# Third layer's projection: row and latent columns as three tiles of seven block products, two gate tiles in the same form with weight sums on GpSimd

## What was changed

Columns 1152 to 2687 (rows and latents) become three tiles of 512 columns, each taken as seven block products; columns 2688 to 2815 become a tile of 128 columns of eight products. The first two gate tiles also become seven block products. The sums of token blocks (`s1` to `s4`) are made by VectorE at the start of the stage; the weight sums (`t1` to `t4`) are made by VectorE for the row tiles and by GpSimd for the gate tiles; the results are put together by VectorE and ScalarE. The buffer `store` holds the sums, so expert tile 10 is loaded in the next stage. The stage is written out instead of going through `project`.

```diff
+    def make_on_vector(self, k, dve):
+        k.vchain(k.nc.vector.tensor_tensor(self.s1, self.tokens(k, 1, 0), self.tokens(k, 1, 1), ALU.add))
+        k.vchain(k.nc.vector.tensor_tensor(self.s2, self.s1, self.tokens(k, 0, 0), ALU.subtract))
+        k.nc.vector.tensor_tensor(self.s4, self.tokens(k, 0, 1), self.s2, ALU.subtract)
+        k.vchain(k.nc.vector.tensor_tensor(self.s3, self.tokens(k, 0, 0), self.tokens(k, 1, 0), ALU.subtract))
+        dve.sem_inc(k.vectors, 1)
+
+    def wait_made(self, k, engine):
+        if self.made:
+            engine.wait_ge(k.vectors, self.made)
+        else:
+            engine.wait_ge(k.pools, self.ready)
+
+    made = None
...
-                pe.wait_ge(k.pools, sums.ready)
+                sums.wait_made(k, pe)
...
+            self.vector_done(pe, i, "t2")
...
+    def first_end(self, k, dve, i):
         self.product_done(dve, i, "p2")
         self.copied(dve, i, "p1")
         self.combine(k, self.place_of(i, 0, 0), self.place_of(i, 0, 0), self.blocks(k, i, 1), ALU.add, "c11")
+
+    def later_sums(self, k, dve, i):
+        self.first_end(k, dve, i)
         self.vector_done(dve, i, "t2")
         self.combine(k, self.weights(k, i, 0, 0), self.weights(k, i, 0, 1), self.weights(k, i, 0, 0), ALU.subtract, "t3")
...
+class SevenGates(SevenFill):
+    POOL_SUMS = 4
+    def __init__(self, k, name, tiles, sums, earlier):
+        super().__init__(k, name, tiles, sums, earlier=earlier)
+        self.k, self.pools_before = k, k.count["pools"]
+        steps = [(i, step) for i in range(len(tiles)) for step in ("c11", "ends")]
+        self.place = {(0, "c11"): 1, (1, "c11"): 2, (0, "ends"): 3, (1, "ends"): 4}
+        assert len(self.place) == len(steps)
+    def weights_done(self, engine, i, step):
+        engine.wait_ge(self.k.pools, self.pools_before + self.POOL_SUMS * i + ("t1", "t2", "t3", "t4").index(step) + 1)
+    def vector_done(self, engine, i, name):
+        if name in ("c11", "ends"):
+            super().vector_done(engine, i, name)
+        else:
+            self.weights_done(engine, i, name)
+    def make_sums(self, k, pool):
+        def subtract(out, a, b):
+            k.nc.gpsimd.tensor_tensor(out, a, b, ALU.subtract).then_inc(k.pools, 1)
+        for i, (slot, before, _) in enumerate(self.tiles):
+            pool.wait_ge(k.w_landed[slot], 16 * (before + 1))
+            if i:
+                self.product_done(pool, i - 1, "p5")
+            subtract(self.t1, self.weights(k, i, 0, 1), self.weights(k, i, 0, 0))
+            self.weights_done(pool, i, "t1")
+            subtract(self.weights(k, i, 0, 1), self.weights(k, i, 1, 1), self.t1)
+            self.product_done(pool, i, "p2")
+            self.weights_done(pool, i, "t2")
+            subtract(self.weights(k, i, 0, 0), self.weights(k, i, 0, 1), self.weights(k, i, 0, 0))
+            subtract(self.weights(k, i, 1, 0), self.weights(k, i, 1, 0), self.weights(k, i, 0, 1))
...
+    part_m, part_q, part_k, part_keys, part_values = stream.parts
+    sums.made = v0 + 1
+    block = k.next_stage()
+    @block.sync
+    def _(sp):
+        k.wait_finished(sp, "tensor", "vector", "scalar", "gpsimd")
         sp.dma_start(mem[:, :, :], k.ins["mem_3"].rearrange("b (t p) d -> p (b t) d", p=P)).then_inc(mem_landed, 16)
+        issue(k, sp, rows.loads[2:])
         for d in range(2):
             sp.dma_start(lora[0:64, d, :], k.ins["rw_w2_3"][0, d]).then_inc(k.loads, 16)
             sp.dma_start(lora[64:128, d, :], k.ins["rw_a2_3"][0, d]).then_inc(k.loads, 16)
         sp.dma_start(s.g_w, k.ins["rw_g2_3"][0]).then_inc(k.loads, 16)
-        annex.load(sp, 10)
+        for part in stream.parts:
+            slot = part["first_slot"]
+            dst, src = stream.tile(part, 0, slot)
+            sp.wait_ge(k.tile_done[slot], part["start"][slot] + 1)
+            sp.dma_start(dst, src).then_inc(k.w_landed[slot], 16)
+        issue(k, sp, gates.loads)
+
+    @block.gpsimd
+    def _(pool):
+        gates.make_sums(k, pool)
...
+        k.achain(nc.scalar.activation(tmp6, tmp6, ACT.Ln, scale=float(2.0 ** 17)))
+        gates.copy_product(k, act, 0, "p1")
+        nc.scalar.activation(tmp6, tmp6, ACT.Exp, scale=-0.5, bias=k.const("ln_norm_scale")).then_inc(k.activations, 1)
+        nc.scalar.activation(decay, decay, ACT.Exp)
...
+        k.wait_finished(pe, "vector", "gpsimd")
+        seven(rows, 0)
+        k.wait_finished(pe, "scalar")
+        seven(rows, 1)
+        turn_memory(pe)
+        seven(rows, 2)
+        rows.vector_done(pe, 1, "ends")
+        eight(part_m)
+        rows.vector_done(pe, 2, "ends")
+        eight(part_q)
+        low_rank(slice(0, 64), 0)(pe)
+        eight(part_k)
+        low_rank(slice(64, 128), 1)(pe)
+        eight(part_keys)
+        eight(part_values)
+        bonus_and_norms(pe)
+        for i, part in enumerate((part_keys, part_values)):
+            pe.wait_ge(k.psum_free[part["first_slot"]], part["copied"][part["first_slot"]] + 2)
+            seven(gates, i)
+        k.finish(pe, "tensor")
...
+        rows.copy_product(k, act, 0, "p1")
+        memory_sums(act)
+        copy_others(rows, 0)
+        rows.copy_product(k, act, 1, "p1")
+        copy_others(rows, 1)
+        copy_memory(act)
+        rows.copy_product(k, act, 2, "p1")
+        copy_others(rows, 2)
+        copy(part_m)
+        latent(act)
+        copy(part_q)
+        sigmoids(w_log, "rw_w0_3", 0)(act)
+        copy(part_k)
+        sigmoids(b, "rw_a0_3", 1)(act)
+        copy(part_keys)
+        copy(part_values)
+        key_norms(act)
+        gates.copy_product(k, act, 0, "p3")
+        decays(act)
+        gates.copy_product(k, act, 0, "u2")
+        gates.copy_product(k, act, 1, "p1")
+        gates.copy_product(k, act, 1, "p3")
+        gates.sigmoid(k, act, 0)
+        gates.copy_product(k, act, 1, "u2")
...
+        rows.first_sums(k, dve, 0)
+        k.wait_finished(dve, "tensor", "scalar", "gpsimd")
+        sums.make_on_vector(k, dve)
+        rows.later_sums(k, dve, 0)
+        rows.first_sums(k, dve, 1)
         dve.wait_ge(mem_summed, 1)
         k.vchain(nc.vector.reciprocal(mem_root, mem_root))
         for t in range(TT):
             nc.vector.tensor_scalar(mem[:, t, :], mem[:, t, :], mem_root[:, t:t + 1], None, ALU.mult).then_inc(mem_normed, 1)
-        wait_copied(k, dve, rows)
+        rows.ends(k, dve, 0)
+        rows.later_sums(k, dve, 1)
+        rows.first_sums(k, dve, 2)
+        rows.ends(k, dve, 1)
+        rows.vector_done(dve, 1, "ends")
+        mix(6, 8, 0, 0)
+        k.vchain(shifted(0, 8, 0, 0))
+        rows.later_sums(k, dve, 2)
+        mix(6, 8, 1, 0)
+        k.vchain(shifted(0, 8, 1, 0))
+        rows.ends(k, dve, 2)
+        rows.vector_done(dve, 2, "ends")
         for d in range(2):
-            mix(6, 9, d, 0)
-            for n in range(9):
-                dst = (r, kt, v)[n // 3][:, 3 * d + n % 3, :]
-                last = nc.vector.scalar_tensor_tensor(out=dst[:, ::-1] if d else dst, in0=tmp[:, n, :], scalar=k.col("rw_mu_rkv_3", d * 9 + n),
-                                                      in1=k.chan[:, 6 + n, PAD:PAD + S], op0=ALU.mult, op1=ALU.add)
-            k.vchain(last)
-        wait_copied(k, dve, latent_rows)
-        for d in range(2):
-            mix(15, 1, d, 9 * d)
-            dst = lat[:, d, :]
-            last = nc.vector.scalar_tensor_tensor(out=dst[:, ::-1] if d else dst, in0=tmp[:, 9 * d, :], scalar=k.cols[:, 1, mu_w[1] + d:mu_w[1] + d + 1],
-                                                  in1=k.chan[:, 15, PAD:PAD + S], op0=ALU.mult, op1=ALU.add)
+            mix(14, 2, d, 2 * d)
+            shifted(8, 1, d, 2 * d)
+            last = shifted_latent(d, 2 * d + 1)
...
+        gates.first_end(k, dve, 0)
...
+        dve.sem_inc(k.vectors, 1)
+        gates.first_end(k, dve, 1)
         nc.vector.tensor_copy(s.decay_c.rearrange("p d j -> p (d j)"), L.rearrange("p d (j s) -> p (d j) s", s=64)[:, :, 63])
...
+        gates.ends(k, dve, 0)
+        gates.ends(k, dve, 1)
+        k.finish(dve, "vector")
...
-    between = {0: {"scalar": memory_sums},
-               1: {"tensor": turn_memory, "scalar": copy_memory},
-               2: {"scalar": latent},
-               3: {"tensor": low_rank(slice(0, 64), 0), "scalar": sigmoids(w_log, "rw_w0_3", 0)},
-               4: {"tensor": low_rank(slice(64, 128), 1), "scalar": sigmoids(b, "rw_a0_3", 1)},
-               6: {"tensor": sums, "scalar": decays}}
...
-        k.wait_finished(pe, "vector")
+        pe.wait_ge(k.vectors, v0)
...
+    @block.sync
+    def _(sp):
+        k.wait_finished(sp, "tensor", "vector")
+        annex.load(sp, 10)
+
     @block.scalar
     def _(act):
+        gates.sigmoid(k, act, 1)
...
-def third_layer_stream(k):
+def third_layer_parts(k, earlier):
     w, w_mem = k.ins["w_in_3"], k.ins["w_mem_kv_3"]
+    inner = k.chan[:, :, PAD:PAD + S]
+    sums = TokenSums(k)
```

(207 more changed lines are left out.)

## The program it belongs to

```python
def third_block(x, mem, ...):
    h = rms_norm_3(x, norm_mix_g[l])
    (na_q, na_k, na_v, p_r, p_k, p_v, lat_w, lat_a, lat_g, mem_q,
     gate_na, gate_rw, gate_mem) = split_columns(h @ w_in[l])
    # widths: 384 x 6, 64, 64, 128, 256, 1024 x 3
    y_na = neighborhood_attention(na_q, na_k, na_v, na_rpb[l])
    y_rw = rwkv7_bidirectional(p_r, p_k, p_v, lat_w, lat_a, lat_g, ...)
    y_mem = memory_attention(mem_q, rms_norm_3(mem, norm_mem_g[l]), w_mem_kv[l])
    merged = sigmoid(gate_na) * (y_na @ w_branch_na[l]) + ...
    x = x + merged @ w_out[l]
    x = x + expert_choice_ffn(rms_norm_3(x, norm_ffn_g[l]), ...)   # 16 experts
```

## Baseline

| | |
|---|---|
| median of the runs | 1972.57 us |
| the profiled execution: its own time, its span | 1972.56 us, 1970.8 us |
| TensorE (PE) busy | 1666.1 us, 85% of the span |
| VectorE (DVE) busy | 592.0 us, 30% |
| ScalarE (ACT) busy | 307.8 us, 16% |
| GpSimd (POOL) busy | 17.9 us, 1% |
| chain that ended last, by engine | PE 62%, DMA 35% |
| granted TensorE clock, mean | 0.917 |

### Profiler output for the unedited kernel

How to read it: one execution, slowest core, us unless ns; L and a number is a source line. 1 busy time by engine, 2 the same in 40 slices (tenths; PEclk the granted TensorE clock), 3 DMA queues, 4 the chain that set the end, 5 groups by cost and what they waited for, 6 DMA issues and landing times.

```text
span 1970.8 us, 27094 instructions
## 1 busy us (share of the span) xinstructions
PE 1666.1 (85%) x11952; PEld 1076.6 (55%) x11952; DVE 592.0 (30%) x1003; ACT 307.8 (16%) x605; POOL 17.9 (1%) x18
## 2 busy tenths in 40 slices
PE   7999999999999999999999966676766666666667
PEld 4988966898799558899885422222222222222222
DVE  2866622465555553365533000000000000000001
ACT  2140413342211122321411000000000000000001
POOL 2000001000000000000000000000000000000000
PEclk8999999999999999999999988877777787878889
DMA  9732280444295135303559999999999999999998
GB/s 316 255 132 87 86 299 25 150 171 169 86 336 169 64 115 196 128 2 83 185 211 395 429 432 432 430 434 430 435 430 432 432 430 434 430 434 430 432 433 339
DMA packets 109573, 558.60 MB, mean 283 GB/s; under 512 B 14312, under 2 KB 49197, under 8 KB 95789
## 3 DMA queue, kind: packets, MB, share of 16 engines
q1 hardware_dynamic: 108857, 556.09, 70.2%
q10 hardware_dynamic: 628, 1.20, 0.2%
HBM read 556.22 MB, written 1.05 MB: 283 GB/s over the span
## 4 chain that ended last, share of the span: by engine, by line
PE 62%; DMA 35%; ACT 1%; DVE 1%; issue 1%; SPq 0%; ACTq 0%; DVEq 0%
DMA ring<-in_w_exp_up 17%; DMA ring<-in_w_exp_down 16%; PE ps L393 9%; PE ps L2592 7%; PE ps L989 7%; PE ps L4353 6%; PE ps L878 4%; PE ps L565 4%; PE ps L4305 4%; PE ps L606 4%; PE ps L2838 3%; PE ps L3415 1%; PE ps L707 1%; DMA ring<-in_w_ada 1%; PE ps L986 1%
## 5 line engine op out<-in xcount | busy, mean ns | idle before, releaser
L4353 PE MATMUL ps<-ring,xn 128*32 128x512 f32 x1984 | 306.8, 773 | 167.5 <-DMA ring<-in_w_exp_up 113.6
L4353 PEld LDWEIGHTS ps<-ring,xn 128*32 128x32 f32 x1984 | 71.3, 137 | 361.1 <-issue 182.4
L4305 PE MATMUL ps<-ring,hT 128*32 128x512 f32 x960 | 146.5, 763 | 103.7 <-DMA ring<-in_w_exp_down 103.2
L4474 DVE TENSOR_TENSOR hT<-hT,ps 128x512 f32<-128x512 f32 x16 | 11.0, 688 | 564.0 <-PE ps L4353 564.0
L393 PE MATMUL ps<-hT,ring 128*128 128x256 f32 x752 | 163.9, 379 | 0.8 <-issue 0.8
L393 PEld LDWEIGHTS ps<-hT,ring 128*128 128x128 f32 x752 | 142.5, 190 | 21.6 <-issue 2.3
L4305 PEld LDWEIGHTS ps<-ring,hT 128*32 128x32 f32 x960 | 34.2, 134 | 205.0 <-DMA ring<-in_w_exp_down 118.6
L4166 PEld LDWEIGHTS ps<-xn,xs 128*128 128x128 f32 x512 | 62.0, 191 | 55.3 <-issue 54.7
L878 PE MATMUL ps<-hT,ring 128*128 128x256 f32 x384 | 91.6, 385 | 0.4 <-issue 0.3
L4478 DVE COPY xn<-ps 128x512 f32<-128x512 f32 x16 | 11.1, 691 | 239.6 <-PE ps L4305 239.6
L4412 ACT ACTIVATE hT<-ps 128x512 f32<-128x512 f32 x16 | 9.6, 597 | 447.1 <-PE ps L4353 447.1
(11 more groups left out here) (630 smaller groups left out, 2010.5 us busy)
## 6 DMA issues: line engine op xcount, KB each, us to landing
ring<-in_w_exp_gate SPq DMA_DIRECT2D x28, 4096.0 KB, 23.5
ring<-in_w_exp_up SPq DMA_DIRECT2D x28, 4096.0 KB, 25.3
ring<-in_w_exp_down SPq DMA_DIRECT2D x27, 4096.0 KB, 23.5
ring<-in_w_in SPq DMA_DIRECT2D x27, 2048.0 KB, 8.1
ring<-in_w_ffn_in SPq DMA_DIRECT2D x11, 2048.0 KB, 8.9
ring<-in_w_exp_gate SPq DMA_DIRECT2D x7, 2048.0 KB, 10.7
ring<-in_w_ffn_out SPq DMA_DIRECT2D x5, 2048.0 KB, 14.5
ring<-in_w_exp_up SPq DMA_DIRECT2D x5, 2048.0 KB, 13.9
```

Of the source, the lines that this page charges most:

```text
L4305: last = nc.tensor.matmul(k.ps[32 * i:32 * i + 32, Y + h, :], act_t[:, i, j, :], down_row(e, 2 * GATES + j, i, opening)[:, h * BANK:(h + 1 ...
L4353: last = nc.tensor.matmul(hidden_block(j, bank), xe[:, 2 * n + cc, :], hidden_columns(slot(e, q, EFF, opening)[:, cc, :], j), start=n == 0 ...
```

## Measured

Change in run time: +0.78%.

The changed kernel takes 1988.65 us (median of six runs, 1985.63 to 1993.06); the kernel before, beside it, 1972.21 us (1971.33 to 1972.90). The ratio is 1.0078, 95% interval 1.0067 to 1.0090: 16.4 us slower. The profiled execution took 1993.06 us with a span of 1991.3 us, the slowest of the six, so its stretches add up to 20.5 us more than the span before.

What follows compares the result with a forecast made beforehand. The prediction took TensorE to bound the changed stretch and summed 1972.6 - 7.2 (shorter tiles) + 3.2 (query tile wait) + 0.4 (late gate sum) = 1969.0 us, 8 times in 10 between 1965.6 and 1973.5 us.

Steps and rivals of the forecast that it cites:

- the forecast gain: Whole kernel: from 1972.6 to 1969.0 us; faster by over 0.2% was given 0.42, within 0.2% 0.47.
- TensorE is the limit in this stage: Changed stretch, 734.85 to 856.66 us: TensorE's rows follow almost without a gap, so its own work and new waits count.
- 1.4 us less for each of five tiles: Row and gate tiles: seven products take 12.5 us a tile instead of 13.9 us, 7.2 us less for five.
- A wait of 3.2 us for the query tile: Behind the 128-column tile: TensorE waits about 3.2 us for a 1536 KB load, taken to need 6.7 us.
- The first-block sum of the second gate tile arrives about when it is needed, 0.4 us lost: Second gate tile: VectorE's sum comes behind four products of 1.76 us each and ScalarE's copies, costing 0.4 us.
- The hand-over to the next stage costs little: End of the changed stage: passing to the next stage costs little; no size was given.
- The prediction's own way to a slower kernel, 1984 us: Gate tiles: GpSimd's subtractions at 5 us each make TensorE wait some 15 us; slower overall was given 0.11.
- The sum of 1969.0 us: Whole kernel: 1972.6 - 7.2 (shorter tiles) + 3.2 (query tile wait) + 0.4 (late gate sum) = 1969.0 us.

## Afterwards

### Why the prediction was wrong

The forecast was 1969.0 us; the kernel took 1988.65 us, where the kernel before took 1972.21 us.

**The main cause.** GpSimd and VectorE slowed each other while both combined tensors that lie in SBUF. VectorE's products of 1536 columns took 3.0 to 3.9 us instead of 1.75 us beside GpSimd's weight subtractions, the sum that TensorE needed in the second gate tile came 27.4 us after the start of the gate tiles (19.1 us with the subtractions cut, as below), and TensorE waited 8.05 us and then ran its next 32 records in 6.4 us instead of 3.6 us, at first at a granted clock of 0.50. With the subtractions cut to one column per chunk, and nothing else changed, VectorE's products took 1.75 us, the wait was gone, and the kernel took 1979.25 us instead of 1988.65 us.

The Trainium skill bears on this: its page "SBUF — State Buffer", section "Who interferes with whom", says that a VectorE instruction with two SBUF inputs contends with a GpSimd instruction that reads SBUF, and it calls the port pair that the two share an exclusive lock. That whoever issues first blocks the other for the whole instruction it says of VectorE's 2-port modes; this case's trace shows it for these two-input products as well. With the subtractions cut to one column per chunk, two of them, which take 0.21 us alone, took 1.49 and 1.83 us beside VectorE's products of 1.76 us, and each ended within 0.1 us of the product beside it (at 837.06 and 838.97 us):

```profile
824.00 0.21 POOL L1139 TENSOR_TENSOR store<-ring 128x4 f32<-128x4 f32 x1 [112.48 <-DMA ring<-in_w_in]
...
835.63 1.49 POOL L1139 TENSOR_TENSOR store<-ring 128x4 f32<-128x4 f32 x1 [3.27 <-PE ps L1004]
837.20 1.83 POOL L1139 TENSOR_TENSOR ring<-ring,store 128x4 f32<-128x4 f32 x1
```

And with the awaited sum moved forward in VectorE's list (a kernel that took 1990.76 us), VectorE's result sums fell into the time of GpSimd's full subtractions, which ended at 855.86 us. Those with one operand in PSUM (`ps`) kept their 0.41 us, while the one with both operands in SBUF took 1.81 us; the same sum for the other tile, after GpSimd was done, took 0.42 us:

```profile
851.06 0.41 DVE L1047 TENSOR_TENSOR tok<-tok,ps 128x256 f32<-128x256 f32 x1
...
851.84 1.81 DVE L1047 TENSOR_TENSOR tok<-tok,store 128x256 f32<-128x256 f32 x1
...
861.50 0.42 DVE L1047 TENSOR_TENSOR tok<-tok,store 128x256 f32<-128x256 f32 x1
```

**The second cause.** The change moved the 2 MB load of expert tile 10 from the start of the projection, where TensorE's matmuls are large, into the opening of the scan, with its many 64x64 matmuls. There TensorE stood still for 2.18 us near the end of the load's 8.6 us, and the low clock behind it made an opening of 16.05 us into one of 21.13 us. With this load moved to a later stage the kernel took 1981.88 us instead of 1988.65 us, and the opening took 15.5 us; with the move of the load alone in the kernel before, that kernel was 4.6 us slower. Without the load and with the cut subtractions the kernel took 1969.30 us, so the two causes are the whole loss: singly they gave back 9.4 us and 6.8 us, together 19.4 us, the loss and about the forecast gain.

**Step by step.**

- "TensorE is the limit in this stage": right before the change. After it, VectorE limits the second gate tile.
- "1.4 us less for each of five tiles" by the seven-product form: right. Two row tiles took 25.1 us, 12.5 us each, and the two gate tiles, with the subtractions cut, 25.5 us with the hand-over, instead of 28.1 us.
- "A wait of 3.2 us for the query tile", whose load can start only late: right, 3.17 us.
- "The first-block sum of the second gate tile arrives about when it is needed, 0.4 us lost": the step that failed. It was worked out with VectorE's products at 1.76 us, which is their pace without GpSimd at work. Without the contention the step would have held, since with the subtractions cut no wait is left; with it the term measured 8.05 us, and 2.8 us more through the clock.
- "The hand-over to the next stage costs little": failed as well. The prediction gave no working for it, and that a load had been moved into the next stage was not costed. The load cost 4.6 us when it alone was moved in the kernel before, and 6.8 us within the change.
- The prediction's own way to a slower kernel, 1984 us, had the right engine and the wrong path: it let TensorE wait some 15 us for GpSimd's own sums. With the awaited first-block sum moved forward in VectorE's list, TensorE ran through the gate tiles beside the full subtractions without a wait. GpSimd's length was never the limit; what it did to VectorE was.
- The sum of 1969.0 us agrees with the 1969.30 us that the kernel took with the subtractions cut and the load moved. There the projection up to the scan was 3.0 us shorter than before in the profile (118.78 us instead of 121.81 us), where the terms of the sum give 3.6 us. That kernel leaves out most of the subtractions, so it is a bound.

**What stays open.** Why the load stops TensorE: the profile's views put these stops down to nothing. The trace's list of DMA packets adds a hint. A queue that it calls "instruction" brings 16 KB at a time. In the opening of the scan its packets start 3.5 to 4.0 us apart where no load runs beside them. With the load, one started 6.2, 5.4 and 5.3 us after the one before it (in the changed kernel, with the subtractions cut, and with the load alone in the kernel before), and TensorE went on 1.5, 1.4 and 1.2 us after that packet had ended. It would fit that TensorE ran out of instructions while their packet was held up by the load; the trace does not say which engine the packets are for, and no run separates this. With the awaited sum moved forward the same load ran beside an opening at half the clock, and there TensorE did not stop. Nor is it shown why the low clock behind a short stop comes in one execution and not in another; behind the wait of 3.2 us for the query tile it came in two of six profiled executions.

### What to carry to other kernels

Idle time of GpSimd is not free for VectorE: before sums are moved to it, look at what VectorE does at that moment, and where a product of two SBUF operands on VectorE stands on the way to TensorE, price it at about twice its duration (here 3.0 to 3.9 us instead of 1.75 us). Where the end of VectorE's list is awaited too, moving the awaited result forward in it may only move the wait; here 8.05 us in the gate tiles became 3.0 us ahead of the scan, and the low clock behind it took the rest. When a buffer's new use forces a load to another time, cost the place where it lands: a load that was free beside large matmuls stopped a run of small ones.

### What was not expected of the hardware

VectorE and GpSimd took turns: products of 1.75 us and subtractions of 2.35 us were begun every 3.7 to 4.0 us on both engines. And a wait of TensorE can cost more than its length: in the table by stretches of the changed kernel (columns: stretch, its length, busy time of each engine, granted clock, share of the DMA engines, GB/s) the clock is 1.00 before the 8 us wait, 0.50 (1.2 of 2.4 GHz) behind it, back at 1.00 in the opening of the scan, and 0.50 once more after the 2.18 us stop.

```profile
843.90:847.60 3.70, 3.70 (x35) 3.65 (x33) 3.70 (x2) 0.37 (x1) 3.54 (x2) 1.00 0.00 0
855.70:859.00 3.30, 3.20 (x15) 3.23 (x16) 1.88 (x6) 1.06 (x1) 0.00 (x0) 0.50 0.00 0
...
864.40:867.00 2.60, 2.60 (x98) 2.60 (x102) 1.34 (x3) 1.06 (x1) 0.00 (x0) 1.00 0.47 113
...
876.00:879.00 3.00, 3.00 (x55) 2.88 (x49) 1.48 (x2) 0.00 (x0) 0.00 (x0) 0.50 0.00 0
```

With the wait filled by products that nobody reads, the granted clock stayed at 1.00 from that wait to the end of the scan's opening, in the one execution profiled. Not every fall follows a wait: in that execution, and in the one with the sum moved forward, the clock also fell to 0.50 or 0.52 at the start of the gate tiles, where TensorE had run without a wait since the query tile and had just done 24 records of 2 columns; the first 32 records of the gate tiles took 5.3 us there instead of 3.65 us. In the other four executions the same work stood there and the clock stayed at 1.00.
